# A fourth plain feed-forward unit ahead of the half products, and the first dwconv diagonals made ahead of the third pair

## The chip, the cores and the metric
The kernel runs on the 8 cores of one Trainium2 chip. Each core does the same work on its own rows, without exchange between the cores. The metric is the time on the device, in microseconds, of the slowest core.

## The reference
One inference step of a decoder trunk with two layers, d_model 2048, over 4 prompts of 2048 rows and 128 sample rows. In short:

```
for i in range(2):
    z = rmsnorm(h, norm_mix[i]) @ w_in[i]            # 2048 -> 4352
    A: u -> causal pooling (2, 4, 8, 16) - u, per-group linear map, scale
    B: g = glu_a * sigmoid(glu_b); dwconv of 31 taps; layernorm; silu; @ conf_pw + bias
    C: sc_b * dwconv3(sc_c * sc_h)
    h = h + concat(A, B, C) @ w_out[i]
    up = rmsnorm(h, norm_ffn[i]) @ w_up[i]           # 2048 -> 2 * 5632
    upc = dwconv3(up)
    h = h + (silu(upc[:, :5632]) * upc[:, 5632:]) @ w_down[i]
    h = h + (p[i] @ ple_proj[i]) * sigmoid(rmsnorm(h, norm_ple[i]) @ ple_gate[i])
y = rmsnorm(h, norm_final)
```

For sample rows each convolution and pooling also reads a history (30 rows of g for the dwconv of 31 taps), and the new histories are outputs.

## The kernel before, in words
**Layout.** A core holds 1104 columns: 64 of halo, 1024 prompt rows, 16 sample rows. Features lie on the partitions, in 16 tiles of 128. The columns are cut into three blocks b = 0, 1, 2 (`CUTS`, up to 376, 740, 1104). Weights come as 128-wide tiles of 512 KB, cast to bf16 on the way, in the order of `TILES`, through seven buffers `wb`, by POOL's queue (`load`, L1889). Eight PSUM banks are handed out in turn (`Banks.take`), and a new user waits until the old content has been read.

**Order.** Each engine has its own program, written out by hand; they meet on counted semaphores. An instruction that waits holds everything behind it on its engine. SP's queue carries the inputs, the copies of g and the histories.

**Layer one, the pairs (B).** A pair j is the two input products gb and ga (TensorE `product`, L507) for each block. VectorE scales both by rstd (`gate`, L1343), ScalarE takes the sigmoid (L1015), and VectorE multiplies them into g (`mix`, L1354; in block 2 also the new state, L1360). Pairs 0 and 1 are made together by `first_pairs`. For the dwconv on TensorE (`conv`, L608, 96 matmuls for a channel tile), g is first copied in 16 shifted pieces into `rep` (`send`: SP at L2012, ScalarE's queue at L1024; for pair 0 all 16 go by SP). There are two such buffers, chosen by `ALT`, and the g buffers alternate too, so `mix(l, j, b)` waits until the copies of pair j - 2 are done. The conv also needs its diagonals, which VectorE builds from constants (`diagonals`, L1369, one buffer: number j waits until conv j - 1 is done). The dwconv of the sample rows is done by VectorE from the history (`sample`, L1375 to L1383: taps, sum, now, sample); the history buffer is one as well, so SP issues history j (`conv_state`, L2020) once the sum of j - 1 is done, and it does so in program order among its sends. POOL adds the conv results up for the layernorm (`mean_sums`, L1905).

`conv_at` and `diag_at` say behind which pair and block the steps stand in layer one: TensorE does conv 0 behind (2, 2), conv 1 behind (3, 0), conv 2 behind (3, 2), conv j - 1 behind (j, 2) from then on. VectorE has diagonals 0 behind block 0 of pair 2, diagonals 1 behind block 2, and sample 0 ahead of the gate of block 2. ScalarE evicts a conv (L1034) ahead of the sigmoid of the same block.

**The feed-forward part.** 44 units; a unit is one tile of each half of w_up. Units 0 to `PLAIN` - 1 are plain: `up` makes 2 x 3 products of 16 matmuls (L507); ScalarE reads each bank and writes the third tap (`taps`, L1126), VectorE adds the two others (L1603), copies the state in block 2 (L1610), adds the history (L1615), ScalarE takes silu (L1137), VectorE multiplies the halves (`act`, L1622). Units 0 and 1 run block by block together. Between the taps VectorE also makes the last norm rows (L1569) and six sums of x quarters (`row_sum`, L1687); ahead of the last block of unit `PLAIN` - 1 it waits for the spill of h and makes four sums of weights for the next unit (`weight_sums`, L1639).

From unit `PLAIN` on (`seven`), the product of a unit is done with seven half products P1 to P7 of 16 matmuls each (L743, `quarter`) in place of eight, on pairs of banks. P1 writes the pair A; ScalarE copies it into the pair B at banks 2 and 3 (`seed_up`, L1140); P6 goes on in A, P2 in B, and so on; P7 needs `T3` (L1709), made once the plain products are done. The pairs other than B rotate over banks 0, 4, 6 (`next_pair`, two turns a unit). From unit 10 on each cycle also holds the half products of w_down (L840).

```
            def plain_steps():
                return [((0, 1), b) for b in range(3)] + [((j,), b) for j in range(2, PLAIN) for b in range(3)]
            js = list(range(PLAIN, FC))
```

Of the kernel before, what the change touches and what calls it, by code (L numbers as in the profile page):

```python
# [31 lines left out]
FST = (0, 8, 16, 24, 32)  # L32
SGS = (8, 8, 8, 8, 8, 4)
SST = (0, 8, 16, 24, 32, 40)
PLAIN = 3
HALF = KC // 2
WQMAX = 270
ROW = W - 32
# [205 lines left out]
def build_program(known):  # L244
# [27 lines left out]
    with ExitStack() as es:  # L272
# [206 lines left out]
        def conv_at(l, j, b):  # L479

            at = {(2, 2): 0, (3, 0): 1, (3, 2): 2} if l == 0 else {(1, 2): 0, (2, 2): 1, (3, 2): 2}
            return at.get((j, b), j - 1 if j > 3 and b == 2 else None)

        def diag_at(l, j, b):

            at = {(2, 0): 0, (2, 2): 1, (3, 1): 2} if l == 0 else {(1, 1): 0, (2, 1): 1, (3, 1): 2}
            return at.get((j, b), j - 1 if j > 3 and b == 1 else None)

        @block.tensor
# [831 lines left out]
        def _(e):  # L1321
# [24 lines left out]
            def mix(l, j, b):  # L1346
                lo, hi = zb(l, b)
                n, i = hi - lo, (b + j) % 2
                v.wait_ge(*a_gate.at(l, j, b))
                v.wait_ge(*v_bank.at(l, "ga", j, b))  # L1350
                if j > 1:
                    for half in copied(l, j - 2):
                        v.wait_ge(*half.at(l, j - 2))
                e.tensor_tensor(out=Gb(j % 2)[:, lo:hi], in0=ta(i, n), in1=tb(i, n), op=ALU.mult).then_inc(*v_gate.up(l, j, b))  # L1354
                gated[i] = (l, j, b)
                if b == 2:
                    if l:
                        v.wait_ge(*s_ns.at(0))
                    o = PE_ - 30 - lo
                    e.tensor_tensor(out=ns_t[:, OFF_C + 46 * j:OFF_C + 46 * j + 46], in0=ta(i, n)[:, o:o + 46], in1=tb(i, n)[:, o:o + 46], op=ALU.mult).then_inc(*v_gate.up(l, j, "state"))  # L1360
                    gated[i] = (l, j, "state")

            def diagonals(l, j):
                wide = cs("cd4", (l * 6 + j) * 32, 32).unsqueeze(2).broadcast_to([128, 32, 32])
                unit = cs("id4", 0, 32).unsqueeze(1).broadcast_to([128, 32, 32])
                v.wait_ge(*s_cst.at())
                if j:
                    v.wait_ge(*filled.at(l, "conv", j - 1, 2))
                e.tensor_tensor(out=d4_v.rearrange("p (q m) -> p q m", q=32), in0=unit, in1=wide, op=ALU.mult).then_inc(*v_diag.up(l, j))  # L1369
# [15 lines left out]

            def pair(l, j):
                for b in range(3):
                    if conv_at(l, j, b) is not None:
                        sample(l, conv_at(l, j, b))
                    gate(l, j, b)  # L1390
                    mix(l, j, b)
                    if diag_at(l, j, b) is not None:
                        diagonals(l, diag_at(l, j, b))

            def short_state(l):
                s4 = shs_v.rearrange("p (j k b) -> p j k b", j=6, k=2)
# [418 lines left out]
            for l in range(L):  # L1815
                for i in range(2):
                    e.memset(rep(l, i)[:, :, 32 * l:32 * l + 4], 0.0).then_inc(*v_set.up(l, "margin", i))
                if l == 0:
                    for q in range(4):
                        first_rows(0, q)  # L1820
                    gate(0, 0, 0)
                    mix(0, 0, 0)
                    first_rows(1, 0)
                    gate(0, 1, 0)
                    first_rows(1, 1)
                    mix(0, 1, 0)
                    first_rows(1, 2)
                    first_rows(1, 3)
                    first_rows(2, 0)
                    gate(0, 0, 1)  # L1830
                    first_rows(2, 1)
                    mix(0, 0, 1)
                    gate(0, 1, 1)
                    first_rows(2, 2)
                    mix(0, 1, 1)
                    first_rows(2, 3)
                    gate(0, 0, 2)
                    gate(0, 1, 2)
                    mix(0, 0, 2)
                    mix(0, 1, 2)  # L1840
                for j in range(0 if l else 2, 6):
                    pair(l, j)
                short_state(l)
                triple(l, 0, lambda b: diagonals(l, 5) if b == 0 else None)
                sample(l, 5)
                triple(l, 1, lambda b: centred(l, b))
                triple(l, 2, lambda b: normed(l, b))
                triple(l, 3)
                pointwise(l)
                pool_in(l, 3)  # L1850
                pool_sums(l, 3)
                triple(l, 4)
                pool_in(l, 2)
                pool_sums(l, 2)
                pool_in(l, 1)
                pool_sums(l, 1)
                pool_in(l, 0)
                pool_sums(l, 0)
                triple(l, 5)
                mix_out(l)  # L1860
                ffn(l)
                embed(l)
# [139 lines left out]
        def _(e):  # L2002
            s = Lane(e)

            def send(l, j, halves):
                g, rv, z = Gb(j % 2), rep(l, ALT[j]), 32 * l
                s.wait_ge(*v_gate.at(l, j, 2))
                if conv_before(j) is not None:
                    s.wait_ge(*filled.at(l, "conv", conv_before(j), 2))
                for t in range(2 * halves):  # L2010
                    for c in range(4):
                        ins = e.dma_start(out=rv[32 * t:32 * t + 32, c, z + t:PE_], in_=g[32 * c:32 * c + 32, z:PE_ - t])  # L2012
                        ins.then_inc(*s_rep[2 * ALT[j]].up(*((l, j) if (t, c) == (2 * halves - 1, 3) else (l, j, t, c)), by=16))

            def conv_state(l, j):
                if j:
                    s.wait_ge(*v_conv.at(l, "sum", j - 1))
                elif l:
                    s.wait_ge(*filled.at(0, "ss", "e", 2))
                e.dma_start(out=hst_v, in_=hc_in[l, :, j, :]).then_inc(*s_hist.up(l, j, by=16))  # L2020
# [64 lines left out]
                    e.dma_start(out=h_t[:, o:o + n], in_=xT[:, o:o + n]).then_inc(*s_hx[4 * b + q].up(by=16))  # L2085
            e.dma_start(out=cst_t[:, ng:NCST], in_=cst_in[:, ng:NCST]).then_inc(*s_cst.up(by=16))
            for l in range(L):
                send(l, 0, 1 if l else 2)
                if l == 0:
                    send(l, 1, 1)  # L2090
                conv_state(l, 0)
                short_state(l)
                for j in range(1 if l else 2, 6):
                    for b in range(3):
                        c = conv_at(l, j, b)
                        if c is not None:
                            conv_state(l, c + 1)
                    send(l, j, 1)
                for g in (3, 2, 1, 0):
                    pool_state(l, g)  # L2100
                s.wait_ge(*v_cat.at(l, "sc", 5, 2))
                e.dma_start(out=ns_out[l], in_=ns_t[:]).then_inc(*s_ns.up(l, by=16))
                e.dma_start(out=op_out[l], in_=hp_in[l, :, :, 16:240]).then_inc(*s_old.up(l, 0, by=16))
                e.dma_start(out=oc_out[l], in_=hc_in[l, :, :, 16:480]).then_inc(*s_old.up(l, 1, by=16))
                e.dma_start(out=os_out[l], in_=hs_in[l, :, :, 16:32]).then_inc(*s_old.up(l, 2, by=16))
                e.dma_start(out=of_out[l], in_=hf_in[l, :, :, :, 16:32]).then_inc(*s_old.up(l, 3, by=16))
                ffn_state(l, 0)
                for k in range(0, KC - WTAIL, 2):
                    for b in range(3):
                        spill(l, b, k, 2)  # L2110
                for b in range(3):
                    spill(l, b, KC - WTAIL, WTAIL)
                ffn_state(l, 1)
                for i in range(3):
                    row_in(l, i)
                for j in range(PLAIN, FC):
                    if j - 1 in SST and j > 1:
                        q = SST.index(j - 1)
                        ffn_saved(l, q - 1)
                        if q + 1 < len(SGS):  # L2120
                            ffn_state(l, q + 1)
                    if down_pair(j) is not None:
                        for i in (STAGED.index(qm) for qm in rows_of(j)):
                            row_out(l, i)
                            row_in(l, i + 3)
                restore(l, 0)
                ffn_saved(l, len(SGS) - 1)
                for k in range(1, 4):
                    restore(l, k)
# [165 lines left out]
```

## Time and profile before
| | us |
|---|---|
| median of 3 runs | 2889.01 |
| lowest, highest | 2887.14, 3322.26 |
| the profiled execution, its own time | 2887.66 |
| its span on the slowest core (core 1) | 2886.1 |
| spans of the eight cores | 2879.6 to 2886.1 |
| TensorE busy (share of the span) | 2813.9 (97%) |
| VectorE busy | 2028.1 (70%) |
| ScalarE busy | 1124.4 (39%) |
| POOL busy | 524.9 (18%) |

The span runs from the first to the last instruction of the slowest core; 1.6 us of the execution's own time lie around it. Busy time counts the instructions that compute, not the issue of DMAs. The mean granted clock of TensorE is 0.993 of full on this core. The first layer's input products and dwconvs run from 14 us to about 180 us, its feed-forward part from 457 us to 1260 us; that of layer two begins at 1876 us.

### The profile page before, as it was taken

What the parts mean: (1) busy time and instruction counts of PE and PEld (TensorE: products, weight loads), DVE (VectorE), ACT (ScalarE), POOL (GpSimd) and SP (SyncE); (2) the same over time, 40 slices, a digit from 0 to 9 for tenths busy, and PEclk for the clock granted to TensorE, in tenths of its full rate; (3) what the DMA queues carried; (4) which work ended last, traced back from release to release, by engine and by line L of the source; (5) the groups of instructions that cost most, each with busy time, mean ns of one, the idle gap of its engine ahead of it and who ended that gap; (6) DMA issues with size and microseconds to landing.
All of it is one profiled execution on the core that took longest, in us unless ns stands there. A gap on an engine that the chain in (4) does not pass through costs nothing.

```text
span 2886.1 us, 61339 instructions; the slowest of 8 cores (2879.6 to 2886.1 us)
## 1 busy us (share of the span) xinstructions
PE 2813.9 (97%) x22571; PEld 2117.8 (73%) x22571; DVE 2028.1 (70%) x3413; ACT 1124.4 (39%) x1802; POOL 524.9 (18%) x751
## 2 busy tenths in 40 slices
PE   6999999999999999999999999989999999999997
PEld 3566666788888888866666666668888888887664
DVE  3475529798888898864544754478888888887456
ACT  4123123444444444445541421224444444444465
POOL 0230142000000000034322302410000000001531
PEclk9999999999999999999999999999999999999998
DMA  8734686468888888885356347765788888887833
GB/s 202 158 77 75 105 171 140 73 137 190 199 206 201 184 204 202 186 183 110 56 114 133 63 84 114 156 127 94 166 207 207 196 197 194 204 202 164 179 64 122
DMA packets 180884, 436.47 MB, mean 151 GB/s; under 512 B 41328, under 2 KB 76912, under 8 KB 180592
## 3 DMA queue, kind: packets, MB, share of 16 engines
q0 software_dynamic: 70016, 213.48, 45.3%
q1 hardware_dynamic: 105552, 212.10, 22.5%
q10 hardware_dynamic: 5024, 6.98, 0.9%
q8 instruction: 186, 3.05, 0.4%
q14 instruction: 106, 0.87, 0.1%
HBM read 535.62 MB, written 102.48 MB: 221 GB/s over the span
## 4 chain that ended last, share of the span: by engine, by line
PE 91%; DVE 4%; issue 2%; DMA 1%; ACT 1%; SPq 1%; DVEq 0%; POOL 0%; ACTq 0%; POOLq 0%
PE ps L743 36%; PE ps L507 31%; PE ps L840 12%; PE ps L702 8%; PE ps L852 2%; PE ps L608 1%; DMA h<-xT 1%; SPq L2012 1%; DVE U L1687 0%; DVE h L1774 0%; DVE xb L1603 0%; DMA wb<-w_in 0%; DVE xa L1569 0%; DVE U L1432 0%; ACT U L1001 0%
## 5 line engine op out<-in xcount | busy, mean ns | idle before, releaser
L507 PE MATMUL ps<-xa,wb 128*128 128x364 bf16 (+7 forms) x3264 | 511.3, 316 | 23.8 <-DMA wb<-w_in 16.1
L507 PE MATMUL ps<-xb,wb 128*128 128x364 bf16 (+6 forms) x3264 | 497.5, 312 | 2.3 <-DVE xb L1679 2.1
L507 PEld LDWEIGHTS ps<-xa,wb 128*128 128x128 bf16 x3264 | 317.9, 98 | 206.0 <-issue 31.8
L507 PEld LDWEIGHTS ps<-xb,wb 128*128 128x128 bf16 x3264 | 318.0, 98 | 172.1 <-issue 5.6
L1662 DVE SCALAR_TENSOR_TENSOR h<-h,cstt 128x1056 f32<-128x1056 f32 (+1 forms) x328 | 425.6, 1297 | 18.9 <-DVE h L1662 2.3
L743 PE MATMUL ps<-U,h 128*128 128x270 bf16 (+1 forms) x2624 | 332.1, 278 | 7.5 <-DVE xa L1709 6.4
L1140 ACT ACTIVATE h<-ps 128x540 f32<-128x540 f32 (+1 forms) x328 | 201.3, 614 | 252.0 <-PE ps L743 247.1
L743 PEld LDWEIGHTS ps<-U,h 128*128 128x128 bf16 x2624 | 257.2, 98 | 55.3 <-issue 8.2
L1108 ACT ACTIVATE U<-h 128x364 bf16<-128x364 f32 (+4 forms) x270 | 133.6, 495 | 308.3 <-DVE h L1503 249.3
L1958 POOL TENSOR_TENSOR U<-U 128x364 f32<-128x364 f32 (+4 forms) x231 | 197.8, 860 | 296.9 <-ACT U L1108 275.6
L1140 ACT ACTIVATE ps<-ps 128x540 f32<-128x540 f32 (+3 forms) x146 | 87.2, 597 | 418.4 <-PE ps L743 285.8
L1889 POOL DMA_DIRECT2D wb<-w_up x176 | 95.4, 542 | 850.2 <-PE ps L743 690.0
L1503 DVE TENSOR_TENSOR h<-ps,h 128x364 f32<-128x364 f32 (+4 forms) x192 | 98.0, 521 | 207.1 <-PE ps L702 145.2
L743 PE MATMUL ps<-xb,wb 128*128 128x262 bf16 x1968 | 235.8, 276 | 6.7 <-DVE U L1610 6.7
L743 PE MATMUL ps<-xa,wb 128*128 128x270 bf16 x1968 | 240.1, 278 | 0.9 <-DVE xb L1603 0.9
L1516 DVE TENSOR_TENSOR h<-ps,h 128x536 f32<-128x536 f32 (+1 forms) x256 | 177.1, 704 | 70.1 <-PE ps L840 61.7
L743 PEld LDWEIGHTS ps<-xb,wb 128*128 128x128 bf16 x1968 | 192.1, 98 | 37.0 <-issue 7.3
L743 PEld LDWEIGHTS ps<-xa,wb 128*128 128x128 bf16 x1968 | 191.3, 97 | 36.6 <-issue 1.3
L1648 DVE TENSOR_TENSOR h<-ps,h 128x540 f32<-128x540 f32 (+1 forms) x164 | 116.2, 709 | 126.1 <-PE ps L743 125.7
L1199 ACT ACTIVATE h<-h,cstt 128x1072 f32<-128x1072 f32 (+1 forms) x164 | 192.4, 1173 | 19.3 <-DVE h L1648 4.2
L1889 POOL DMA_DIRECT2D wb<-w_down x96 | 62.7, 653 | 582.6 <-PE ps L743 500.2
L743 PE MATMUL ps<-U,wb 128*128 128x270 bf16 (+1 forms) x1312 | 164.3, 276 | 0.0
(199 smaller groups left out, 3953.9 us busy)
## 6 DMA issues: line engine op xcount, KB each, us to landing
wb<-w_up POOLq DMA_DIRECT2D x176, 512.0 KB, 8.9
wb<-w_in POOLq DMA_DIRECT2D x68, 512.0 KB, 6.6
h<-hspill SPq DMA_DIRECT2D x64, 536.0 KB, 9.0
hspill<-h SPq DMA_DIRECT2D x64, 536.0 KB, 10.2
h<-hspill SPq DMA_DIRECT2D x64, 520.0 KB, 9.4
hspill<-h SPq DMA_DIRECT2D x64, 520.0 KB, 10.0
wb<-w_down POOLq DMA_DIRECT2D x64, 512.0 KB, 7.2
wb<-w_out POOLq DMA_DIRECT2D x32, 512.0 KB, 8.8
```

What stands on the lines that cost most here:

```text
L507: ins = e.matmul(out, lhsT=lhs(k), rhs=rhs(k), start=first and k == ks[0], stop=key is not None and k == ks[-1])
L702: ins = e.matmul(out, lhsT=w[:, 0, k, :], rhs=catv(l, k, lo, hi), start=n == 0, stop=n == KC - 1)
L743: ins = e.matmul(out[:, c, 0:wq(l)], lhsT=lhs[:, 128 * k:128 * k + 128], rhs=rhs(c)[:, k, :], start=first and k == 0, stop=k == 7, skip_gr ...
L840: ins = e.matmul(out[:, c, 0:n], lhsT=lhs[:, 128 * k:128 * k + 128], rhs=rhs[:, k, c, :], start=first and k == 0, stop=k == 3, skip_group_ ...
L1108: e.activation(out=s.sq(U_t, m, b, n), in_=h1(m, lo, hi), func=AF.Square).then_inc(*a_sq.up(l, what, m, b))
L1140: e.activation(out=out, in_=bank, func=AF.Identity).then_inc(*a_quad.up(l, name, j))
L1199: e.activation(out=row_acc(j, i)[:, 0:n], in_=up_row(l, j, i)[:, 8:8 + n], func=AF.Identity, scale=cs("ffw", (l * FC + j) * 6 + 3 * i + 2) ...
L1516: e.tensor_tensor(out=part, in0=ps_t[:, i:i + 2, 0:n], in1=part, op=ALU.add).then_inc(*v_down.up(l, name, j))
L1648: e.tensor_tensor(out=quad(l, j, 1, side), in0=banks_of(l, "E", j), in1=snap, op=ALU.add).then_inc(*v_quad.up(l, ("C21", "C22")[side], j))
L1662: ins = e.scalar_tensor_tensor(out=acc[:, 0:npr], in0=up[:, 6 + k:6 + k + npr], scalar=cs("ffw", o + 3 * i + k), in1=acc[:, 0:npr], op0=AL ...
L1889: e.dma_start(out=wb_t[:, i % NWB, 0:nt * nk * 128].rearrange("p (t c) -> p t c", t=nt), in_=src).then_inc(*s_w[i % NWB].up(i, by=16))
L1958: e.tensor_tensor(out=acc, in0=acc, in1=sq, op=ALU.add).then_inc(*g_sum.up(l, what, "acc", m, b))
```

## The change
Four things change. `PLAIN` is 4 in place of 3, in both layers: unit 3 is made by plain products, and the half products start with unit 4. In layer one VectorE makes the diagonals of conv 0 right behind pairs 0 and 1, ahead of the first gate of pair 2. In pair 2 of layer one the sample step stands at the end of block 2, behind gate, mix and diagonals 1, in place of ahead of the gate. SP issues the first history of layer one ahead of the sends of pairs 0 and 1 instead of behind them.

```
-PLAIN = 3
+PLAIN = 4
...
         def diag_at(l, j, b):
 
-            at = {(2, 0): 0, (2, 2): 1, (3, 1): 2} if l == 0 else {(1, 1): 0, (2, 1): 1, (3, 1): 2}
+            at = {(2, 2): 1, (3, 1): 2} if l == 0 else {(1, 1): 0, (2, 1): 1, (3, 1): 2}
             return at.get((j, b), j - 1 if j > 3 and b == 1 else None)
...
             def pair(l, j):
                 for b in range(3):
-                    if conv_at(l, j, b) is not None:
+                    if conv_at(l, j, b) is not None and (l, j) != (0, 2):
                         sample(l, conv_at(l, j, b))
                     gate(l, j, b)
                     mix(l, j, b)
                     if diag_at(l, j, b) is not None:
                         diagonals(l, diag_at(l, j, b))
+                    if conv_at(l, j, b) is not None and (l, j) == (0, 2):
+                        sample(l, conv_at(l, j, b))
...
                     gate(0, 1, 2)
                     mix(0, 0, 2)
                     mix(0, 1, 2)
+                    diagonals(0, 0)
                 for j in range(0 if l else 2, 6):
                     pair(l, j)
...
             e.dma_start(out=cst_t[:, ng:NCST], in_=cst_in[:, ng:NCST]).then_inc(*s_cst.up(by=16))
             for l in range(L):
+                if l == 0:
+                    conv_state(l, 0)
                 send(l, 0, 1 if l else 2)
                 if l == 0:
                     send(l, 1, 1)
-                conv_state(l, 0)
+                else:
+                    conv_state(l, 0)
                 short_state(l)
```

## Rows read from the trace of the kernel before

**Rows 1.** The page: the chain that ended last, shares of the span by engine.
```profile
PE 91%; DVE 4%; issue 2%; DMA 1%; ACT 1%; SPq 1%; DVEq 0%; POOL 0%; ACTq 0%; POOLq 0%
```

**Rows 2.** Waits of TensorE: line, what it waited for, us in total, times, longest.
```profile
PE ps L743 <- DVE U L1610: 6.7, 1, 6.7
```

**Rows 3.** Timeline of TensorE, layer one: start, us, line, operation, count, idle before.
```profile
82.75 3.77 PE L608 MATMUL ps<-xb,U 128*32 128x346 bf16 x96 [2.65 <-DVE U L1369]
...
95.53 5.36 PE L608 MATMUL ps<-xb,U 128*32 128x346 bf16 x96 [3.81 <-DVE U L1369]
...
110.79 3.77 PE L608 MATMUL ps<-xb,U 128*32 128x346 bf16 x96
```

**Rows 4.** Timeline of VectorE, same stretch: mix, taps, diagonals, taps, diagonals.
```profile
80.81 0.55 DVE L1354 TENSOR_TENSOR U<-U 128x376 bf16<-128x376 f32 x1 [9.93 <-DMA xb<-U]
...
89.01 0.99 DVE L1375 TENSOR_TENSOR U<-U,cstt 128x480 f32<-128x480 f32 x1 [4.76 <-DMA U<-hc]
...
93.86 1.22 DVE L1369 TENSOR_TENSOR U<-cstt 128x1024 bf16<-128x1024 f32 x1
100.00 1.44 DVE L1375 TENSOR_TENSOR U<-U,cstt 128x480 f32<-128x480 f32 x1 [4.92 <-DMA U<-hc]
...
107.14 1.22 DVE L1369 TENSOR_TENSOR U<-cstt 128x1024 bf16<-128x1024 f32 x1
```

**Rows 5.** Timeline of ScalarE: the last eviction of conv 0.
```profile
86.62 0.55 ACT L1034 ACTIVATE xb<-ps,cstt 128x348 f32<-128x348 f32 x1 [0.62 <-PE ps L608]
```

**Rows 6.** SP's sends (timeline); DMAs issued 86 to 100 us: count, KB, us to landing.
```profile
68.48 15.72 SPq L2012 DMA_DIRECT2D xb<-U  x24
...
wb<-w_in POOLq DMA_DIRECT2D x5, 512.0 KB, 13.9
...
U<-hc SPq DMA_DIRECT2D x1, 240.0 KB, 8.8
```

**Rows 7.** Timeline of TensorE, entry to the half products, layer one: P1, P6, later.
```profile
479.59 22.54 PE L507 MATMUL ps<-xa,wb 128*128 128x366 bf16 x146 [0.19 <-DVE xa L1569]
503.07 2.00 PE L743 MATMUL ps<-xa,wb 128*128 128x270 bf16 x16 [0.93 <-DVE xb L1603]
511.48 3.76 PE L743 MATMUL ps<-U,h 128*128 128x270 bf16 x16 [6.42 <-DVE xa L1709]
...
516.98 2.03 PE L743 MATMUL ps<-U,h 128*128 128x270 bf16 x16
...
529.96 2.03 PE L743 MATMUL ps<-U,h 128*128 128x270 bf16 x16
```

**Rows 8.** Timeline of VectorE there: first of four weight sums, taps, last history add.
```profile
502.73 0.68 DVE L1639 TENSOR_TENSOR h<-wb 128x1024 bf16<-128x1024 bf16 x1
...
506.72 1.26 DVE L1603 SCALAR_TENSOR_TENSOR xb<-ps,cstt,xb 128x348 f32<-128x348 f32 x2
...
509.68 0.18 DVE L1615 TENSOR_TENSOR xb<-xb,U 128x32 f32<-128x32 f32 x1
```

**Rows 9.** Timeline of TensorE, the same entry in layer two: P1, P6, later.
```profile
1882.80 36.46 PE L507 MATMUL ps<-xb,wb 128*128 128x314 bf16 x240
1925.92 3.65 PE L743 MATMUL ps<-xb,wb 128*128 128x262 bf16 x16 [6.66 <-DVE U L1610]
1930.62 3.65 PE L743 MATMUL ps<-U,h 128*128 128x262 bf16 x16 [1.05 <-ACT ps L1140]
...
1936.40 1.98 PE L743 MATMUL ps<-U,h 128*128 128x262 bf16 x16
...
1949.00 1.98 PE L743 MATMUL ps<-U,h 128*128 128x262 bf16 x16
```

**Rows 10.** Timeline of VectorE in layer two: the copy that frees P1's bank.
```profile
1925.50 0.17 DVE L1610 COPY U<-ps 128x18 f32<-128x18 f32 x1
```

**Rows 11.** Windows, TensorE: stretch, us, busy (count), granted clock, DMA share, GB/s.
```profile
92.00:100.00 8.00, 4.47 (x80) 0.79 1.03 197
...
1919.00:1936.00 17.00, 9.29 (x47) 0.60 0.32 60
```

More of the change, by code:

```diff
@@ L34 @@
 SST = (0, 8, 16, 24, 32, 40)
-PLAIN = 3
+PLAIN = 4
 HALF = KC // 2
@@ L484, in diag_at @@
         def diag_at(l, j, b):
-            at = {(2, 0): 0, (2, 2): 1, (3, 1): 2} if l == 0 else {(1, 1): 0, (2, 1): 1, (3, 1): 2}
+            at = {(2, 2): 1, (3, 1): 2} if l == 0 else {(1, 1): 0, (2, 1): 1, (3, 1): 2}
             return at.get((j, b), j - 1 if j > 3 and b == 1 else None)
@@ L1387, in pair @@
                 for b in range(3):
-                    if conv_at(l, j, b) is not None:
+                    if conv_at(l, j, b) is not None and (l, j) != (0, 2):
                         sample(l, conv_at(l, j, b))
@@ L1393, in pair @@
                         diagonals(l, diag_at(l, j, b))
+                    if conv_at(l, j, b) is not None and (l, j) == (0, 2):
+                        sample(l, conv_at(l, j, b))
             def short_state(l):
@@ L1840, in _ @@
                     mix(0, 1, 2)
+                    diagonals(0, 0)
                 for j in range(0 if l else 2, 6):
@@ L2087, in _ @@
             for l in range(L):
+                if l == 0:
+                    conv_state(l, 0)
                 send(l, 0, 1 if l else 2)
@@ L2090, in _ @@
                     send(l, 1, 1)
-                conv_state(l, 0)
+                else:
+                    conv_state(l, 0)
                 short_state(l)
```

## The prediction
> **What bounds the kernel now.** The chain that ended last is read first: nine tenths of it is TensorE [rows 1]. So a change pays by taking TensorE work away or by closing gaps in front of it. The waits, longest in total first, then say which gaps are large, and the one row shown is the second longest single wait of the run [rows 2]. (The longest, 16.1 us for w_in in the first 35 us, is out of this change's reach.) The timelines of each engine around the gaps come next, for who is late and by how much; last the granted clock, since a gap also costs the slow matmuls behind it.
>
> Two places have gaps that this change can touch. (1) Layer one, pairs 2 and 3: TensorE idles 2.65 us ahead of the first dwconv and 3.81 us ahead of the second, each time for the diagonals; the second dwconv then takes 5.36 us where the first and third take 3.77 [rows 3]. (2) The entry to the half products, in both layers. In layer one P1 comes 0.93 us late, P6 another 6.42 us [rows 7]; in layer two P1 comes 6.66 us late and P6 1.05 us more [rows 9]. The granted clock is 0.79 of full from 92 to 100 us and 0.60 from 1919 to 1936, a mix of 1.2 and 2.4 GHz [rows 11]: in both the engine had stood idle 3.8 us or more. After 2.65 us it was not slower. One product of a half cycle takes 12.98/7 = 1.85 us in layer one (516.98 to 529.96) and 12.60/7 = 1.80 in layer two (1936.40 to 1949.00); from 511.48 to 516.98 two took 5.50, 1.8 too many; from 1925.92 to 1936.40 three took 10.48 less 1.05 idle, 4.0 too many [rows 7, 9]. The entries cost 0.93 + 6.42 + 1.8 = 9.2 us and 6.66 + 1.05 + 4.0 = 11.7 us.
>
> Why they are late: VectorE. The plain products of unit 2 end at 502.1 (479.59 + 22.54), but VectorE's last tap work on them ends only at 509.9 [rows 7, 8]. It brought a backlog from the norm rows, makes the row sums of x between the taps, and puts four weight sums (4 x 0.69 = 2.8 us) ahead of the last block [rows 8]. In layer two it is the same picture: products end at 1919.3 (1882.80 + 36.46), the copy that frees P1's bank at 1925.7 [rows 9, 10]. ScalarE can seed P6's bank only after its last silu of the plain units, so it is late with VectorE.
>
> **The change, part by part.**
> *A fourth plain unit.* It replaces a half cycle of 12.98 or 12.60 us by 96 plain matmuls. 146 took 22.54 us and 240 took 36.46 [rows 7, 9]: 96 x 0.153 = 14.7 us. Cost +1.7 us and +2.0 us. Weight loads, their number and their queue stay as they are: four weight tiles a unit pass POOL's queue as before, and no plain unit waited for a tile here.
> What VectorE does meanwhile: a block is two pairs of taps (1.26 us a pair) and an act product, with the copies of the last block 3.1 us (506.72 to 509.86) [rows 8], 2.8 to 3.0 without; the six row sums are used up in unit 2, so nothing else is in unit 3 but the weight sums, which move there with the tile sum's wait for the spill. Layer one: unit 2 ends 2.8 us sooner, at 507.0. Unit 3's first block, 507.0 to 509.8. Its second waits for the products: they end 9.6 us into the unit, at 511.7, ScalarE's tap takes 0.6, VectorE ends at 513.7. Weight sums to 516.5. Last block with copies: first copy at 518.3, last at 519.7. TensorE ends the unit at 516.7.
> Which bank does P1 need? Counting the banks by eight from the code: in layer one the units 0 to 2 end in banks 0,1 (block 1) and 2,3 (block 2), so six more banks put block 2 of unit 3 on 0 and 1: P1 now waits for the very last copy, 519.8, an idle of 3.2 us. ScalarE's silu runs under P1, then P1's end, the seed and P6: 1.05 us as in layer two [rows 9]. The clock behind 3.2 us of idle lies between no loss (after 2.65) and 1.6 (5.36 less 3.77, after 3.81) [rows 3]; then P6 after another gap may double that, so 0 to 3.2; I take 1.7. Sum 3.2 + 1.05 + 1.7 = 6.0 against 9.2, less the 1.7 of longer work: **1.5 us gained** (ends: 3.2 gained, 0.8 lost with the gap also 0.8 longer).
> Layer two: the pairs of banks rotate in threes, two turns a unit, so two turns fewer move the start of layer two by two banks and the six of the extra unit make it eight: P1's bank is again that of the last block's first half. Same reckoning: unit 2 ends at 1924.2, unit 3's blocks at 1927.0 and 1930.5, weight sums 1933.3, first copy 1935.2; TensorE ends at 1933.6 to 1934.0. Idle 1.5, then 1.05, no clock loss at such gaps: 2.6 instead of 11.7, less 2.0: **7.1 us gained** (ends: 9 gained; 2 gained if a gap of 3 us and a slow clock stay).
> Nothing behind it was late for these units: in the half cycles TensorE runs without a gap, VectorE catches up, and the act rows of unit 3 are done sooner than before.
>
> *Diagonals 0 ahead of pair 2.* VectorE stood idle 9.93 us up to 80.81 for the copies of pair 0 and made the diagonals (1.22) only then; now they lie inside that idle time, at 69. The dwconv 0 needs the same copies, so it starts at 80.8 instead of 82.75: 1.9 us gained, 0.7 idle left [rows 3, 4].
> *First history ahead of the sends.* It was issued behind 24 copies that took SP's queue 15.72 us, landed at 89.0, and kept diagonals 1 back to 93.86 [rows 4, 6]. Now it goes out at about 35. It adds 240 KB behind the constants, 1 to 2 us of DMA time beside weight tiles that no product waits for there; the sends are not later, since they wait for the gates till 68.5.
> *Sample 0 behind diagonals 1.* dwconv 0 ends at 84.6; its last eviction (0.55) [rows 5], a sigmoid of the same size, the mix 0.5 and diagonals 1.2 give diagonals 1 at 87.9. TensorE's block of pair 3 takes 5.2 (from 82.75 + 3.77 to 95.53 less 3.81) and ends at 89.8, so the second dwconv waits for nothing: 5.7 us sooner, and at full clock 1.6 more, 7.3 in all at the end of it.
> **What is late next:** SP's wait for history 1 stands on sample 0's sum, with pair 2's sends queued behind it, and sample 0 has moved back in order. Its sum comes at 87.9 + 2.1 = 90.0, only 1.1 us sooner than now (89.01 + 2.1). History 1 took 8.8 us to land [rows 6]; VectorE stands at sample 1 for it, and behind sample 1 are the gates of pair 3, which free banks, and diagonals 2. From 100.00 to the end of diagonals 2 are 8.4 us [rows 4]. New: landing 98.8, diagonals 2 at 107.2, third dwconv there instead of 110.79 [rows 3]: **3.5 us gained** of 7.3. The sends delayed to 90.4 take 5 us and land by 102: hidden. Lower end 0, if the history lands 3 us later than I take it; upper end 7.3. Behind pair 4 VectorE has caught up.
> The Trainium skill (DMA: Bandwidth & Descriptors, Anatomy of one DMA) gives a fixed 2.0 us and the bytes at 436 GB/s, an estimate of 2.6 us for 240 KB. The row with 8.8 us contradicts that for this stretch, where five weight tiles have just been issued [rows 6]; by the rule the start would give all of 7.3.
>
> **Sum** against the profiled execution's own 2887.66 us (span 2886.1 and 1.6 around it): 3.5 + 1.5 + 7.1 = 12.1 us less, 2875.6. The median shown is 1.35 higher, so I predict a median of 2877 us.
>
> **Rivals.**
> (a) *The entry stays as late* (slower). If unit 3 leaves VectorE as far behind as unit 2 did (7.8 us in layer one), P1 in layer one, now bound to the last copy, idles 7.8, then 1.05 and 4.0 of slow clock: 12.9 against 9.2, and 1.7 more work, 5.4 lost; layer two keeps its gap and loses 2.0. With 3.5 gained at the start: 2893. It decides where VectorE's unit, 9.3 + 2.8 us, reaches TensorE's 14.7. Against it: 2.6 us of slack a unit, and 2.4 us of tile sums that now come later. Chance 0.07.
> (b) *The history lands early*: that the first history took 4.8 us (84.2 to 89.0) [rows 4, 6] rather than 8.8 speaks for it, the weight tiles against. Start 7.3: 2873. The rule of the Trainium skill above leads here too. Chance 0.17.
> (c) *Diagonals moved for nothing*: history 1 lands as late as now, 100.0, since copies and tiles share the same engines; start 0: 2880.5. Chance 0.12.
> (d) *The entries close altogether* (clock never falls, copies sooner): 3 us more, 2874. Chance 0.09.
> **Forecast** 0.5, with a range of its own of 2871 to 2883. 0.05 for what I don't see.
>
> **Numbers.** The range 2867 to 2888 holds the forecast with its ends, (b), (c) and (d), the scatter of some 2 us between medians, and leaves out (a) and the unseen. Two per cent, about what a measurement of this kernel can tell from no change, is 58 us; every case lies within it: faster 0.02, same 0.97, slower 0.01.
>
> **What would show it.** In the profile after: no wait ahead of the second dwconv, at full clock; a wait of about 1 us ahead of the first; a new one ahead of the third, on diagonals. VectorE still idle for a history ahead of sample 1, ending near 98.8. P1 of layer one idle about 3 us, released by a copy, P6 about 1 us; in layer two both under 2 us; the granted clock there near full. The first half cycle about 1.7 and 2.0 us later plus those gaps. Wrong it would be if VectorE still runs 6 us or more behind at the last plain block, if history 1 lands before 95, or if weight tiles are waited for in unit 3.

## The result, and the profile after
The changed kernel takes 2881.01 us (median) against 2888.44 us of the kernel before, measured beside it: a ratio of 0.9974, with a 95% interval of 0.9964 to 0.9983, or 7.5 us. That is a quarter of a per cent, small but clear of the scatter. The profiled execution took 2879.39 us, its slowest core is core 6 (2877.8 us).

To see where the time went, three stretches are read on every core, since the profile holds all eight: the *start*, from the first of the 112 plain matmuls that hold pair 2 to the first product of pair 4 behind the third dwconv; and in each layer the *entry*, from the first product of the feed-forward part to the first half product of w_down at L840 (one of w_down's stands 2.8 us ahead of it, at L852). Means over the eight cores, us:

| | start | entry, layer one | entry, layer two |
|---|---|---|---|
| before | 50.1 (48.5 to 52.4) | 151.4 | 148.9 (147.3 to 150.0) |
| after | 49.7 (47.9 to 51.3) | 150.0 (148.2 to 152.0) | 143.2 (143.2 to 143.3) |
| gained | 0.5 | 1.4 | 5.6 |

Together 7.5 us: the gain is the entry of layer two, a little of layer one, and next to nothing of the start. A second profile of the changed kernel (`f4_change_again`, below) has 49.1, 150.5 and 143.4, so the mean of one stretch can differ by 0.6 us from one profile to the next, and less than that is no finding. For the first nine kernels of the next section one group of four cores always had a lower granted clock, so they have no ratio and are compared by these stretches, the start over all eight cores, the entries over those with a mean granted clock of 0.987 or more (two to four of them).

The timeline of TensorE after, core 6, at the start (columns as in [rows 3], start in us, duration, line, operation, count, idle before and its releaser):

```profile
80.36 3.77 PE L608 MATMUL ps<-xb,U 128*32 128x346 bf16 x96 [1.09 <-DMA xb<-U]
84.06 5.27 PE L507 MATMUL ps<-xa,wb 128*128 128x376 bf16 x32
89.26 3.77 PE L608 MATMUL ps<-xb,U 128*32 128x346 bf16 x96
92.97 7.58 PE L507 MATMUL ps<-xa,wb 128*128 128x364 bf16 x48
104.06 5.01 PE L507 MATMUL ps<-xa,wb 128*128 128x364 bf16 x16 [3.52 <-DVE U L1343]
109.00 4.06 PE L608 MATMUL ps<-xb,U 128*32 128x346 bf16 x96
```

The two waits of [rows 3] for diagonals are gone (1.09 us for the copies of g are left ahead of the first dwconv), and the second dwconv comes at 89.26 with no gap, at full clock. Up to there 6 us are gained on this core, 4.6 on the mean of the eight. Then a new wait stands in the same stretch: the last of pair 3's six products waits 3.52 us for a bank that VectorE's gate (L1343) frees, and it runs at the slow clock (5.01 us for 16 matmuls, 2.63 at full clock). All eight cores have this wait, 1.13 to 3.52 us, and six of them, not this one, wait another 0.41 to 1.95 us for diagonals 2 ahead of the third dwconv. VectorE, in the same core:

```profile
85.93 1.22 DVE L1369 TENSOR_TENSOR U<-cstt 128x1024 bf16<-128x1024 f32 x1
87.06 0.98 DVE L1375 TENSOR_TENSOR U<-U,cstt 128x480 f32<-128x480 f32 x1
...
100.42 0.97 DVE L1375 TENSOR_TENSOR U<-U,cstt 128x480 f32<-128x480 f32 x1 [10.62 <-DMA U<-hc]
...
103.37 1.01 DVE L1343 TENSOR_TENSOR U<-ps,rstd 128x376 f32<-128x376 f32 x2 [0.24 <-DVE xb L1383]
```

Diagonals 1 are made at 85.93 instead of 93.86 [rows 4]; but VectorE then stands 10.62 us at sample 1 for the second history, with the gates of pair 3 behind it. That history is issued by SP at 89.19 and lands 11.1 us later (the view of DMAs issued from 86 to 100 us):

```profile
wb<-w_in POOLq DMA_DIRECT2D x5, 512.0 KB, 15.8
...
U<-hc SPq DMA_DIRECT2D x1, 240.0 KB, 11.1
```

The entries to the half products, TensorE, core 6, layer one and layer two:

```profile
478.16 37.17 PE L507 MATMUL ps<-xa,wb 128*128 128x366 bf16 x242 [0.22 <-DVE xa L1571]
518.43 3.02 PE L743 MATMUL ps<-xa,wb 128*128 128x270 bf16 x16 [3.11 <-DVE xb L1617]
522.52 3.72 PE L743 MATMUL ps<-U,h 128*128 128x270 bf16 x16 [1.06 <-ACT ps L1140]
...
1933.71 1.95 PE L743 MATMUL ps<-xb,wb 128*128 128x262 bf16 x16 [2.13 <-DVE U L1612]
1936.71 1.98 PE L743 MATMUL ps<-U,h 128*128 128x262 bf16 x16 [1.05 <-ACT ps L1140]
```

In layer one P1 waits 3.11 us. The profile names L1617, the last operation on the plain units; by the code P1's bank is free one operation earlier, with the last copy (L1612), which ends at 518.18, 0.25 us ahead of P1 as in layer two. P6 waits another 1.06 us for ScalarE's seed, and both run partly at half clock. In layer two the waits are 2.13 and 1.05 against 6.66 and 1.05 [rows 9], and on no core of this execution is clock lost behind them; elsewhere it was: core 5 of `f4_change_again` took 3.55 us for P1 after the same 2.13.

### The profile page after: what moved, and what is told of

Same layout as the page of the kernel before. It is cut to its first block, busy times and chain, and to the rows that moved or that the text cites. A ratio compares the mean times of both kernels' runs of the same rounds, so it can differ in the third digit from the quotient of the medians.

```text
span 2877.8 us, 61299 instructions; the slowest of 8 cores (2870.3 to 2877.8 us)
## 1 busy us (share of the span) xinstructions
PE 2815.8 (98%) x22539; PEld 2113.2 (73%) x22539; DVE 2023.7 (70%) x3419; ACT 1120.8 (39%) x1804; POOL 525.4 (18%) x751
## 4 chain that ended last, share of the span: by engine, by line
PE 91%; DVE 4%; DMA 2%; issue 2%; ACT 1%; SPq 0%; DVEq 0%; POOL 0%; ACTq 0%; POOLq 0%
PE ps L743 36%; PE ps L507 32%; PE ps L840 12%; PE ps L702 7%; PE ps L852 2%; PE ps L608 1%; DVE xb L1571 1%; DMA h<-xT 1%; DVE h L1776 0%; DMA U<-hc 0%; DMA wb<-w_in 0%; SPq L2015 0%; DVE xa L1571 0%; DVE U L1434 0%; ACT L1006 0%
## 5 line engine op out<-in xcount | busy, mean ns | idle before, releaser
L507 PE MATMUL ps<-xa,wb 128*128 128x364 bf16 (+7 forms) x3360 | 528.5, 317 | 25.8 <-DMA wb<-w_in 14.5
L507 PE MATMUL ps<-xb,wb 128*128 128x364 bf16 (+5 forms) x3360 | 511.8, 312 | 2.6 <-DVE xb L1681 2.1
L507 PEld LDWEIGHTS ps<-xa,wb 128*128 128x128 bf16 x3360 | 328.0, 98 | 214.8 <-issue 35.9
L1664 DVE SCALAR_TENSOR_TENSOR h<-h,cstt 128x1056 f32<-128x1056 f32 (+1 forms) x320 | 415.4, 1298 | 17.0 <-DVE h L1664 0.5
L743 PE MATMUL ps<-U,h 128*128 128x270 bf16 (+1 forms) x2560 | 322.4, 277 | 2.1 <-ACT ps L1140 2.1
L743 PEld LDWEIGHTS ps<-U,h 128*128 128x128 bf16 x2560 | 250.2, 98 | 48.1 <-issue 2.8
L743 PE MATMUL ps<-xb,wb 128*128 128x262 bf16 x1920 | 227.8, 274 | 2.2 <-DVE U L1612 2.1
L743 PEld LDWEIGHTS ps<-xa,wb 128*128 128x128 bf16 x1920 | 187.0, 97 | 38.2 <-issue 3.5
```

Source lines behind the costliest of these rows:

```text
L507: ins = e.matmul(out, lhsT=lhs(k), rhs=rhs(k), start=first and k == ks[0], stop=key is not None and k == ks[-1])
L743: ins = e.matmul(out[:, c, 0:wq(l)], lhsT=lhs[:, 128 * k:128 * k + 128], rhs=rhs(c)[:, k, :], start=first and k == 0, stop=k == 7, skip_gr ...
L1664: ins = e.scalar_tensor_tensor(out=acc[:, 0:npr], in0=up[:, 6 + k:6 + k + npr], scalar=cs("ffw", o + 3 * i + k), in1=acc[:, 0:npr], op0=AL ...
```

## The experiments
Each kernel is compared by the three stretches; the last three have ratios too. Of `f1_banks` only cores 4 and 5 are read, for the start too. The kernel before was profiled once, and not beside these.

| kernel | start | entry, layer one | entry, layer two |
|---|---|---|---|
| four plain units alone (`e1_plain_only`) | 50.4 | 149.3 | 143.6 |
| order of the start alone (`e2_start_only`) | 49.7 | 151.0 | 149.7 |
| three plain units in layer one, four in two (`e4_layer_one_three`) | 49.2 | 152.1 | 145.4 |
| change and two history buffers (`e3_two_histories`) | 46.5 | 151.5 | 143.6 |
| change, weight tiles held back (`e5_tiles_wait`) | 47.2 | 150.8 | 144.4 |
| change, weight sums behind the taps (`e6_sums_behind`) | 49.4 | 148.9 | 143.8 |
| the same, three plain units (`e7_sums_behind_plain3`) | 49.3 | 149.9 | 147.0 |
| two history buffers, sums behind (`e8_all`) | 45.8 | 148.8 | 143.7 |
| change, banks turned (`f1_banks`, two cores) | 49.1 | 147.4 | 144.3 |
| change, banks turned and seed first (`f2_banks_seed`) | 49.8 | 145.0 | 141.0 |
| that and two history buffers (`f3_all`) | 46.2 | 145.0 | 141.0 |
| change again (`f4_change_again`) | 49.1 | 150.5 | 143.4 |

### The change taken apart
Two parts alone. `e1_plain_only`:
```
 # the kernel before
-PLAIN = 3
+PLAIN = 4
```


> The kernel before with four plain units and nothing else of the change. If the gain sits in the entries to the half products, it takes over nearly all of it: layer two 6.6 us, layer one 0.6 us, together 7.2 us, ratio 0.9975. If the gain came from the first layer's pairs, this one gains under 3 us. If the stalls had only moved, it loses the 3.7 us of longer plain work.

Measured: the start as before (50.4), the entries 149.3 and 143.6. So the fourth unit brings 2.1 and 5.3 us, all of the entries' gain. (The four cores read in layer one lie from 148.1 to 150.8, so 2.1 is not told from the 1.4 of the whole change.)

`e2_start_only`:
```
 # the changed kernel
-PLAIN = 4
+PLAIN = 3
```


> Three plain units as before; only the order of diagonals, sample and first history is changed. From the trace after the change: about 1 us gained (the third dwconv at 109 instead of 110.8 to 111.6 us), ratio 0.9996, hardly to be told from none. As the prediction had it: 3.5 us, ratio 0.9988. The theory of a bank held by the gate of pair 3 has TensorE idle 2 to 4 us ahead of the last product of pair 3, released by that gate.

Measured: the start takes 49.7 against 50.1, the entries as before (151.0, 149.7). The cores lie 48.5 to 51.6, so a gain of 0.4 on the mean is not told from none. On core 1 the dwconvs start 18.3, 27.2 and 45.0 us into the stretch, against 20.2, 33.0 and 48.3 before: the second is 6 us sooner, the third 3. On the mean of the cores the third is only 0.7 sooner.

`e4_layer_one_three`, four plain units in layer two only:
```
 # the changed kernel
-PLAIN = 4
+PLAINS = (3, 4)        # and PLAINS[l] wherever PLAIN stood
```


> The changed kernel with four plain units in layer two and three in layer one. By the trace the fourth unit gives layer one 0.6 us, so this is 0.6 us slower than the changed kernel (ratio 0.9976), layer two as there: P1 about 2 us late, since the banks of layer two start two places earlier by the turns of layer one, and P1's bank would then be that of block 2's last product or of block 1; the gap may be 1.2 us longer for it. If layer one had gained the 1.5 us predicted, ratio 0.9979. If the longer plain unit only costs in layer one, this kernel is faster by up to 1.7 us (0.9968).

Measured: layer one is back at 152.1, layer two at 145.4, 2.2 us worse than with four in both though its own code is the same. The timeline of TensorE on core 6, entry of layer two:

```profile
1935.02 3.30 PE L743 MATMUL ps<-xb,wb 128*128 128x262 bf16 x16 [3.12 <-DVE xa L1617]
```

P1's wait is 3.12 us, to the end of VectorE's work on unit 3, in place of 2.13 to a copy halfway. That is the shift of banks which layer one's number of turns hands to layer two: without it P1's bank is the last product's. The 1.0 us of wait was expected (1.2); the slow clock behind it (3.30 us for P1, 1.95 at full clock) came on top. Layer one's 152.1 is the mean of two cores.

### The new wait at the start
`e3_two_histories`, a second buffer:
```
 # the changed kernel
 conv_state(l, j):
-    if j: wait v_conv "sum" j - 1
+    if j > 1: wait v_conv "sum" j - 2
-    dma hst_v <- hc_in[l, :, j, :]
+    dma (second buffer if j % 2 else hst_v) <- hc_in[l, :, j, :]   # and a semaphore of its own
...
-                    conv_state(l, 0)
+                    conv_state(l, 0)
+                    conv_state(l, 1)
```


> The changed kernel with a second history buffer, so that histories 0 and 1 of a layer are both issued ahead of the sends and history j waits for the sum of j - 2. If history 1 with its 11 us to land is what took the rest of the gain at the start, VectorE does not wait at sample 1, the third dwconv starts near 103.5 instead of 109, and the time falls by about 5 us against the changed kernel, 12 us against the one before (ratio 0.9957). If the copies of pair 2 are as late as the history (they took 10 us to land too), the dwconv waits for them instead, up to 105, and 3 to 4 us are left. If the stall is VectorE's own work, nothing changes (ratio 0.9974).

Measured: start 46.5, 3.1 us less than with the change alone. Its TensorE timeline, core 3 (lines stand two further down in this kernel):

```profile
86.40 3.77 PE L610 MATMUL ps<-xb,U 128*32 128x346 bf16 x96
90.10 10.04 PE L509 MATMUL ps<-xa,wb 128*128 128x364 bf16 x64
100.62 3.77 PE L610 MATMUL ps<-xb,U 128*32 128x346 bf16 x96 [0.48 <-DMA xb<-U]
```

The last four products of pair 3 run through. What is left ahead of the third dwconv is 0.48 us for the copies of g, 1.56 on core 1, and from none to 2.54 over the cores. That is the second branch of the expectation: the copies are the next wait, right behind the history.

`e5_tiles_wait`, tested why the history takes so long:
```
 # the changed kernel, POOL's load()
+                if i == NWB + 2:
+                    g.wait_ge(*s_hist.at(0, 1))
                 if i == NWB + 1:
```


> The changed kernel, and POOL holds its weight tiles from the tenth on until history 1 has landed; one tile instead of five is in flight beside it. If the tiles are what stretches the history's landing to 11 us, it lands in 4 to 5 us (near 94), the copies of pair 2 as well in 3 to 4, the third dwconv starts near 104, and about 5 us are gained against the changed kernel (ratio 0.9957), if no product then waits for its late tile. If the queue behind SP's own copies stretches it, it still takes 8 us or more and the time is as with the change (0.9974) or worse by the tiles' delay.

Measured: start 47.2, 2.5 us less. With the tiles held back, the same DMA at the same place lands in 4.6 us on core 1 (4.5 to 6.2 over the cores), where the changed kernel has 9.9 on core 1 and 8.7 to 11.1 over the cores; the copies of pair 2 take 3.6 to 5.0 us on core 1 instead of 8.7 to 10.8. DMAs of this kernel issued from 84 to 92 us, core 1:

```profile
xb<-U SPq DMA_DIRECT2D x4, 67.9 KB, 3.6
...
U<-hc SPq DMA_DIRECT2D x1, 240.0 KB, 4.6
```

and TensorE there:

```profile
90.56 10.04 PE L507 MATMUL ps<-xa,wb 128*128 128x364 bf16 x64
102.27 3.77 PE L608 MATMUL ps<-xb,U 128*32 128x346 bf16 x96 [1.67 <-DVE U L1369]
```

So the weight tiles on POOL's queue make SP's transfer take twice as long. Neither experiment gave the 5 us expected: another wait is next each time, for the copies in one (up to 2.54 us) and for diagonals 2 in the other (1.49 to 1.95 us). What the Trainium skill states in DMA: Bandwidth & Descriptors, section Issuing engines are not separate DMA queues, that transfers issued from different engines run on the same 16 DMA engines and interleave, agrees with this. The estimate of 2.6 us from the same page's fixed cost and 436 GB/s, which it fits to transfers that GpSimd issues, is far under every landing of this second history, 4.5 us at the least. The first history of the kernel before came near it: 2.9 to 3.0 us on five cores, 4.3 to 4.7 on the other three. Core 0 of the kernel before, DMAs issued from 81 to 83 us:

```profile
U<-hc SPq DMA_DIRECT2D x1, 240.0 KB, 2.9
```

### The entries
`e6_sums_behind`:
```
 # the changed kernel, VectorE's ffn()
                         spilled(v, l)
-                        weight_sums(l, PLAIN)
...
                 while sums_left:
                     row_sum(l, *sums_left.pop(0))
+                weight_sums(l, PLAIN)
```


> The changed kernel with the four weight sums (2.8 us of VectorE) moved from ahead of the last plain block to behind it. They are needed by P6 and later, the taps by P1 through its banks and by ScalarE's seed. If the 3.1 us in front of P1 and the slow clock behind it in layer one are that 2.8 us, P1 comes at once, P6 about 1 us behind it at full clock, and layer one gains 5 to 6 us, layer two its 2.1 us: 7 to 8 us against the changed kernel, ratio 0.9947 against the one before. If P6 then waits for the sums instead, 2 to 3 us of it are left. If something else frees the bank, nothing changes.

A miss. The timeline of TensorE, layer one, core 5:

```profile
512.55 3.25 PE L743 MATMUL ps<-xa,wb 128*128 128x270 bf16 x16 [2.36 <-DVE xb L1617]
```

and that of VectorE:

```profile
510.96 1.26 DVE L1605 SCALAR_TENSOR_TENSOR xb<-ps,cstt,xb 128x348 f32<-128x348 f32 x2 [0.63 <-ACT xb L1126]
512.14 0.17 DVE L1612 COPY U<-ps 128x18 f32<-128x18 f32 x1
512.22 0.18 DVE L1617 TENSOR_TENSOR xb<-xb,U 128x32 f32<-128x32 f32 x1
```

P1's wait shrank only from 3.11 to 2.36. VectorE has now nothing ahead of the last taps and waits itself (0.63 us) for ScalarE's tap of the last product. Those 2.36 us are the plain latency from the last product's end over ScalarE's tap, VectorE's two taps and the copy: no backlog, but the price of P1's bank being that of the last product. Of the 2.8 us of sums only 0.75 had shown in P1's wait. The stretch of layer one fell by 1.1 us (147.8 to 150.1 on four cores), which the slow clock's spread can also make. In layer two P1's wait fell from 2.13 to 0.39, but P6 then waits 2.13 instead of 1.05, for the sums; nothing gained (143.8 against 143.2).

`e7_sums_behind_plain3`:
```
 # e6_sums_behind
-PLAIN = 4
+PLAIN = 3
```


> The same move of the sums, with three plain units and the change at the start. It asks whether the fourth unit is needed at all. VectorE is 7.8 us behind at the end of unit 2; 2.8 of it go. I expect 2 us less in layer one and 4 us less in layer two, with 1 us of the start: ratio 0.9976. If the sums alone were the cause, it would reach the kernel with four units and sums behind, less 3.7 us of plain work: ratio 0.9935.

Measured: 149.9 and 147.0 against 151.4 and 148.9 before: 1.5 and 1.9 us. The expectation had 2 and 4. P6 idles 4.25 us in layer one, for the sums. In layer one three units with the sums behind do as well as the change (150.0); in layer two, on the two cores read, they stay 3.8 us behind it (143.2), and there the fourth unit is needed.

`e8_all`, two history buffers and the sums behind:
```
 # e3_two_histories with the move of e6_sums_behind
```


> The changed kernel with two history buffers and the weight sums behind the last plain block. If the two are independent, their gains add: about 5 us at the start and 7 to 8 us at the entries, 20 us against the kernel before, ratio 0.9930. If one of them only hides behind the other's stall, it stays at the better of the two.

Measured: 45.8, 148.8, 143.7: both effects stand beside each other, as small as each alone. Against the kernel before that is 4.3, 2.6 and 5.2, or 12 us in the three stretches where 20 were expected.

`f1_banks` went for the bank itself:
```
 # the changed kernel; the rotation of bank pairs
-                    return (0, 4, 6)[(turn[0] - 1) % 3]
+                    return ((4, 6, 0), (0, 4, 6))[l][(turn[0] - 1) % 3]
```


> The changed kernel; only the turn of the bank pairs is started elsewhere, so that P1's pair is not the one of the last plain products: in layer one the order is 4, 6, 0, in layer two it stays 0, 4, 6, where the shift from layer one now puts the second product of block 0 and the first of block 1 on banks 0 and 1. If the last plain product's bank sets the 3.1 us, P1 follows the plain products at once in both layers. P6 still waits for ScalarE's seed behind the last silu: 2.5 to 3 us idle in layer one, about 2 in layer two. From the start of the feed-forward part to the first w_down product: layer one 148.5 us or less against a mean of 150.0, layer two 142.5 against 143.3. If the banks are not what holds P1, it stays at 3.1 us.

On core 4, layer one:

```profile
509.76 2.00 PE L743 MATMUL ps<-xa,wb 128*128 128x270 bf16 x16
514.34 3.67 PE L743 MATMUL ps<-U,h 128*128 128x270 bf16 x16 [2.58 <-DVE xa L1711]
```

P1 follows the plain products with no wait, P6 idles 2.58 us (expected 2.5 to 3). The releaser named is the tile sum at L1711; but P6 doesn't wait for that one, it waits for ScalarE's seed, which ends at nearly the same time, 513.98, behind the silu at 512.97. Layer one takes 147.4 us (148.5 or less expected).

Layer two is a miss: 144.3 us on these two cores where 142.5 was expected, 1.1 more than with the change. The same core there:

```profile
1923.23 1.95 PE L743 MATMUL ps<-xb,wb 128*128 128x262 bf16 x16
1928.08 3.33 PE L743 MATMUL ps<-U,h 128*128 128x262 bf16 x16 [2.90 <-DVE xb L1711]
```

P1 comes with no wait (2.13 before), but P6 waits 2.90 us in place of 1.05 and then runs partly at the slow clock. P1 comes sooner, but the seed, behind the last silu, hardly: P6 starts 4.7 us behind the end of the plain products, 5.1 with the change, and the slow clock takes more than that. The bank alone is worth nothing there.

`f2_banks_seed` takes the seed ahead of that silu:
```
 # f1_banks, ScalarE's ffn()
-                silu(l, *behind)
                 spilled(a, l)
...
                         seed_up(l, cur)
+                        if cur == PLAIN:
+                            silu(l, *behind)
```


> As the kernel with the banks turned, and ScalarE seeds P6's bank ahead of the last silu of the plain units, which the seed doesn't need. If ScalarE's order is what is left, P6 is idle 1.1 us in both layers, no clock is lost, and the stretch to the first w_down product is 146.6 us in layer one (150.0 less 3.1 and 0.2 and what the slow clock cost) and 141.2 in layer two. If the bank of B is late instead (in layer two banks 2 and 3 are those of block 1 and 2), P6 idles 2 us there.

The timeline of TensorE, core 5, layer one:

```profile
513.30 2.00 PE L743 MATMUL ps<-xa,wb 128*128 128x270 bf16 x16
516.37 2.03 PE L743 MATMUL ps<-U,h 128*128 128x270 bf16 x16 [1.06 <-ACT ps L1140]
```

and that of ScalarE, the seed and the silu now behind it:

```profile
515.40 0.61 ACT L1140 ACTIVATE ps<-ps 128x540 f32<-128x540 f32 x1 [1.27 <-PE ps L743]
516.51 0.51 ACT L1137 ACTIVATE xb<-xb 128x364 f32<-128x364 f32 x1 [0.50 <-DVE xb L1618]
```

P1 and P6 take 2.0 us each, the single wait left is 1.06 us, and it is the same on all eight cores; in layer two it is 1.16. The entries take 145.0 and 141.0 us (expected 146.6 and 141.2): 5.0 and 2.2 us less than with the change. The ratio is 0.9956 (0.9942 to 0.9971). The profiled execution, 2883.4 us, is the slowest of the five behind that ratio, which start at 2871.5: on cores 6 and 7 the first two dwconvs of the start took 4.53 us in place of 3.77, and without these cores the start is 49.3. Why is open.

`f3_all` and `f4_change_again`, on the same chip:
```
 # f3_all: f2_banks_seed with the buffers of e3_two_histories
 # f4_change_again: the changed kernel
```


> The kernel with banks turned and the seed first, and the two history buffers. If the parts are independent: 3.2 us at the start, 3.4 in layer one and 2.1 in layer two against the changed kernel, so 8.7 us less than that and 16 less than before, ratio 0.9945.

> The changed kernel itself, beside the others on this chip, to have its three stretches from the same chip: start 49.7 us on the mean of the cores (from the 112 plain matmuls of pair 2 to the first product of pair 4), 150.0 us and 143.3 us from the start of each feed-forward part to the first w_down product. Ratio 0.9974 as measured before.

Measured: `f3_all` 2869.89 us, ratio 0.9937 (0.9921 to 0.9953); `f4_change_again` 2880.62 us, ratio 0.9972 (0.9960 to 0.9984), which repeats the result. The stretches of `f3_all` are 46.2, 145.0 and 141.0, sum 10.7 us less than the changed kernel's first profile (49.7, 150.0, 143.2), and the medians of the two on this chip also differ by 10.7 us, so the stretches account for the time. The intervals of `f2_banks_seed` and of the change again overlap, those of `f3_all` and of the change again don't. `f3_all` lies 18 us under the kernel before.

## Why the prediction was right or wrong
The forecast was 2877 us, 12.1 us gained; 7.5 were. The sign, the place and the mechanism of the entries held, and the time lies in the range. The step that failed is the 3.5 us of the start, of which 0.5 came. Point by point:

**The fourth unit's own price** was 1.7 and 2.0 us. The 242 matmuls of 37.17 us in layer one give 96 x 0.1536 = 14.7 us, as taken, and a half cycle stays at 12.98; in layer two 242 took 36.31, which makes the price 1.8.

**Entry of layer one**: forecast 1.5 gained; the cores give 1.4 and the part alone 2.1. The waits came as worked out, 3.11 for 3.2 and 1.06 for 1.05, and the bank came free with the very last copy, as the count of banks said. VectorE's last block ended 3.0 us behind the products (518.28 against 515.33), in place of 7.8. The slow clock was taken at 1.7 us: P1 and P6 together lost from nothing (core 0: 2.00 and 2.03 us) to 3.5 us (core 4: 3.76 and 3.76), 1.6 on the mean and 2.7 on core 6. That 1.7 was so near is partly luck: it was chosen between 0 and 3.2, and the second profile of the same kernel lost 1.9 on the mean, with 0.9 us gained in this stretch.

**Entry of layer two**: forecast 7.1 gained, 5.6 found. Mechanism right, size off, by two terms. P1 waits 2.13, not 1.5: the freeing copy ended 1.9 us behind the products, where I had 1.2 to 1.6. And the 11.7 us lost before were core 1's. In cores 3, 4 and 6 of the kernel before, P6 ran at full clock after the same gap (1.98 us instead of 3.65), and over all cores the stretch was 148.9, not core 1's 149.8.

**Diagonals 0 ahead of pair 2** came as said: made at 68.19, the dwconv waits for the copies of g (0.8 us on core 1, 1.09 on core 6), and starts 18.4 us into the stretch on core 1 against 20.2.

**Sample 0 behind diagonals 1**: the second dwconv had no wait and full clock, 5.7 us sooner in the stretch on core 1 (27.3 for 33.0), as said.

**What is late next** is the step that failed. I named the wait (SP behind sample 0's sum, VectorE at sample 1), took 8.8 us for the history's landing, and had 3.5 us left of 7.3. On core 1, which I had read, the times came close: sample 1 at 99.17 for a landing at 98.8, the third dwconv at 107.41 for 107.2, 2.8 us sooner in the stretch than before. But of these 2.8 us only 1.1 were left at the end of the stretch. The timeline of TensorE after, core 1:

```profile
102.84 3.77 PE L507 MATMUL ps<-xa,wb 128*128 128x364 bf16 x16 [2.33 <-DVE U L1343]
...
107.41 5.50 PE L608 MATMUL ps<-xb,U 128*32 128x346 bf16 x96 [0.80 <-DVE U L1369]
```

I had counted 1.6 us of slow clock as gained at the second dwconv and put nothing for the clock behind the new wait, without a reason: the third dwconv took 5.50 us in place of 3.77. I had also named the banks that the gates free in one clause and not put them into the sum. The last product of pair 3 waits 2.33 us for its bank; on core 1 that cost no time of its own, as the dwconv waits for diagonals 2 in any case, but on core 6 that product, late by 3.52 us and slow (5.01 us), ends last and is what the dwconv follows.

The rest is that I read one core. On core 1 the wait ahead of the second dwconv was 3.81 us, the longest of the eight; the mean was 1.9. Over the eight cores the waits in this stretch fell only from 4.8 to 4.5 us (for diagonals 0 and 1 before; for copies, the bank and diagonals 2 after) and the slow clock from 1.4 to 1.1, and that is the 0.5. The step which should have paid, issuing the second history sooner, did nothing on the mean: it was issued 27.4 us into the stretch in place of 27.8, took 9.9 us in place of 9.1, and landed at 37.3 in place of 36.9. That is the rival *Diagonals moved for nothing* (chance 0.12), with its reason: the history lands as late as before. Holding the weight tiles back shows that it is they (4.6 us).

**First history ahead of the sends** did no harm. It was issued at 31 to 35 us and took 24 to 26 us to land, behind inputs and constants; sample 0 needed it only at 83 us or later.

The rival *The entry stays as late* fell: VectorE had 1 us of waits of its own in unit 3 (0.28 and 0.71 us, for ScalarE's taps). The rival *The history lands early* needed a cause that the change didn't bring; the runs with a second buffer and with held tiles are what it would have looked like, and there too the start gained only 3.6 and 2.9 us of 7.3. *The entries close altogether* was not this change, but it was to be had: it took another bank and the seed ahead of the silu.

Of the signs named, those of the first two dwconvs, the wait at sample 1 and the waits at P1 and P6 of layer one stood in the profile. P1 of layer two was 2.13 instead of under 2. The wait on diagonals ahead of the third dwconv stood on six cores (0.41 to 1.95 us), but on all eight a wait for the gate stood one product ahead of it, which I had not listed.

## What to carry to other kernels
When a stage with rotating banks follows one that drains slowly, count on which bank the first user lands: here the choice of bank and the place of one copy were worth 7 us of the entries together, as much as the whole change (the bank alone nothing in layer two), and the count of turns in one layer moved it in the next. Moving a step back in one engine's order also moves what another queue issues on its completion; if there is one buffer, the next transfer's whole landing time, under the load of that moment, is the new bound. Take stalls and clock losses from all cores, not from the slowest: its losses are the large ones, and a sum over them promises more than the median gives.

## What the hardware showed that I had not expected
The same gap costs differently from core to core. After an idle of 3.11 us ahead of P1 the granted clock, in 8 us from 0.43 us ahead of P1 on, was 0.58 of full on core 6 and 1.00 on core 0 of the same execution, with the same 6.50 us of busy time (windows, TensorE: stretch, us, busy and count, granted clock, DMA share, GB/s; core 6, then core 0):

```profile
518.00:526.00 8.00, 6.50 (x32) 0.58 0.35 63
```
```profile
514.60:522.60 8.00, 6.50 (x55) 1.00 0.30 60
```

Of the two levels, 1.2 and 2.4 GHz, core 6 ran mostly at the lower one for the 16 matmuls on either side of the second gap and core 0 never did. Eight cores with equal gaps therefore spread over 3.9 us in that stretch (148.2 to 152.0), and with the gap closed over 1.0 (144.9 to 145.9). A longer gap is not the dearer one either: ahead of the second dwconv of the kernel before, core 3 idled 1.97 us and then took 5.45 us, while core 5 idled 2.00 and took 3.77.

The first two histories of layer one, 240 KB each on SP's queue, landed in 2.9 to 4.7 us and 8.7 to 10.0 us in the kernel before, and in 24 to 26 us and 8.7 to 11.1 us in the changed one; with the weight tiles held back the second landed in 4.5 to 6.2. Only for the second is it shown what it shares the engines with.
